# Routing each tile as its logits arrive, and a new order of projection blocks, selection and exponentials ahead of the first experts

## The chip, the cores and the metric

The kernel runs on one core of a Trainium2 chip (trn2). The metric is the device time of one execution in microseconds (us), the median of several runs. Engines: PE (TensorE, matrix products), DVE (VectorE), ACT (ScalarE), POOL (GpSimd) and SP (SyncE, which here only issues DMA).

## The reference, cut to what matters

The layer works on 256 prompt rows and 64 sample rows of 1024 numbers. A mixer (pooling, a gated MLP with a spatial product, and an output product) gives `h`. Then comes a mixture of experts: a router picks one group of four, and the two best of the eight experts in it.

```python
g_logits = (x @ w_rg + b_rg).astype(jnp.float32)
g_prob = jax.nn.softmax(g_logits, axis=-1)
_, g_idx = lax.top_k(g_logits, 1)
e_logits = (x @ w_re + b_re).astype(jnp.float32).reshape(N, N_EXPERT_GROUPS, EXPERTS_PER_GROUP)
e_sel = jnp.take_along_axis(e_logits, g_idx[:, :, None], axis=1)[:, 0]
e_val, e_idx = lax.top_k(e_sel, TOP_K_INNER)
e_w = jax.nn.softmax(e_val, axis=-1) * jnp.take_along_axis(g_prob, g_idx, axis=1)
...
for e in range(N_EXPERTS):
    h = jax.nn.silu(x @ w_eg[e]) * (x @ w_eu[e])
    out = out + combine[:, e:e + 1] * (h @ w_ed[e]).astype(jnp.float32)
```

Last comes a per-layer embedding: `h = h + (p @ w_ple) * sigmoid(rmsnorm(h) @ w_ple_gate)`, and a final norm. There are 32 experts with three matrices of 2 MB each (1024 x 512 twice, 512 x 1024), 201 MB in all, and everything is float32.

## The kernel before, in words

The 320 rows are three tiles of 128, 128 and 64 (`TILES`, `ROWS`). Each engine has its own hand-written program; semaphores tie them together (`wait_ge`, `then_inc`), and `link` makes a DVE instruction wait for the one before it. An engine runs its program strictly in the written order.

**Router.** For each tile DVE adds the mixer's product to `h` (`add_mixed`), ACT and DVE work out the inverse root of the norm (`inverse_root`), PE transposes `h` (`turn_h`), DVE copies the result (`copy_turned`) and PE makes the 36 logits (`logits`). When all three tiles' logits are there, DVE finds for all tiles at once the group, then the two experts, and writes a 0/1 table `memb` of members. PE turns `memb` into places by products with a triangular matrix (the counts, into the bank `PLACES`): the place of a token in its expert's list.

**Slots.** Each expert has 48 slots. DVE compares places with slot numbers (`choose`), which gives a 0/1 selection `sel`; PE multiplies it by the token numbers (`pick_slots`) and gets which token each slot holds. `pick_slots(q, 0)` does this for the first pair of experts alone, so that POOL can start the first gather of rows (`xg<-hn_rows`); `pick_slots(q, 1)` does all 16 pairs, and `all_slots` reads the result. `place_weights` puts the routing weights of the last pair into `comb_t`, which PE turns (`turn_weights`) and ACT copies (`comb`).

**PLE blocks.** `ple_product(n)`, n = 0 to 5, are the six blocks of `p @ w_ple`. They are put where PE would wait otherwise; `copy_ple(n)` on ACT takes them out of PSUM.

**Experts.** Sixteen pairs of experts, one pair a round (`step`), each of 12 units (`u`): half a matrix of 2 MB. For a unit ACT rounds most of the weights to a high part (`high_w`, in the page `hi<-ring`), DVE subtracts to get the low part (`low_w`, `ring_low<-ring,hi`), and PE multiplies both (`multiply`). An even unit has 2048 columns that way, an odd one 1536 and one block that PE takes whole. The gathered rows are transposed (`turn_x`) and split in the same way (`high_x`, `low_x`). When two units of a buffer of the ring are done, SP loads the next matrix into it (`load_slots`, semaphore `unit_done`). Round 0 (`n == 0`) leaves out units 4 and 5 and has its own order on ACT, DVE and PE; there the turned weights stand ahead of unit 2. ACT's `comb` copy stands ahead of the copy `gu` of the first gate product; unit 7's high part needs the buffer of unit 3 and so the end of unit 3.

## Time and profile before

| | us |
|---|---|
| median of 3 runs | 671.9 (671.47 to 671.96) |
| the profiled execution | 671.71 |
| its span | 669.5 |
| PE busy | 645.4 (96%) |
| DVE busy | 548.2 (82%) |
| ACT busy | 480.4 (72%) |
| POOL busy | 143.1 (21%) |

The span goes from the first to the last instruction; the profiled execution's own time is 2.2 us longer. A busy PE is not a PE at its peak. The DMA engines moved 237.71 MB, at 355 GB/s on average. The granted clock of PE was 0.995 of full speed over the span.

### The profile page before, as it was taken

What the parts mean: (1) busy time and instruction counts of PE and PEld (TensorE: products, weight loads), DVE (VectorE), ACT (ScalarE), POOL (GpSimd) and SP (SyncE); (2) the same over time, 40 slices, a digit from 0 to 9 for tenths busy, and PEclk for the clock granted to TensorE, in tenths of its full rate; (3) what the DMA queues carried; (4) which work ended last, traced back from release to release, by engine and by line L of the source; (5) the groups of instructions that cost most, each with busy time, mean ns of one, the idle gap of its engine ahead of it and who ended that gap; (6) DMA issues with size and microseconds to landing.
All of it is one profiled execution on the core that took longest, in us unless ns stands there. A gap on an engine that the chain in (4) does not pass through costs nothing.

```text
span 669.5 us, 8763 instructions
## 1 busy us (share of the span) xinstructions
PE 645.4 (96%) x2861; PEld 450.2 (67%) x2861; DVE 548.2 (82%) x580; ACT 480.4 (72%) x458; POOL 143.1 (21%) x149
## 2 busy tenths in 40 slices
PE   9999999799999999999999999999999999998995
PEld 4567544376777787777778777777777777775342
DVE  3258123679999999999999999999899998998644
ACT  3210201659989898898989898988899898984443
POOL 4000000313151331314144141413223131311000
PEclk9999999899999999999999999999999999999998
DMA  9987933579899999999999999999999999998301
GB/s 295 388 290 290 397 136 140 173 296 364 326 390 427 428 429 427 428 428 426 428 425 430 426 428 428 426 430 426 431 424 428 425 428 429 428 379 295 133 17 63
DMA packets 32337, 237.71 MB, mean 355 GB/s; under 512 B 8924, under 2 KB 10268, under 8 KB 19509
## 3 DMA queue, kind: packets, MB, share of 16 engines
q1 hardware_dynamic: 26589, 231.33, 84.7%
q0 software_dynamic: 4624, 5.08, 2.2%
q10 hardware_dynamic: 1104, 1.05, 0.5%
q8 instruction: 11, 0.18, 0.1%
q14 instruction: 9, 0.07, 0.0%
HBM read 233.14 MB, written 14.17 MB: 369 GB/s over the span
## 4 chain that ended last, share of the span: by engine, by line
PE 67%; DMA 13%; DVE 9%; issue 5%; ACT 4%; DVEq 0%; POOL 0%; ACTq 0%; POOLq 0%; SPq 0%
PE ps L934 14%; PE ps L935 14%; DMA ring<-in_w_eu_dram 9%; PE ps L937 7%; DVE ring_low L1655 6%; PE ps L948 5%; PE ps L845 5%; PE ps L1046 5%; ACT hi L1182 3%; DMA ring<-in_w_eg_dram 3%; PE ps L712 3%; PE ps L751 3%; PE ps L758 3%; PE ps L745 3%; PE ps L881 1%
## 5 line engine op out<-in xcount | busy, mean ns | idle before, releaser
L1655 DVE TENSOR_TENSOR ring_low<-ring,hi 128x1536 fp32r<-128x1536 f32 (+1 forms) x189 | 373.6, 2016 | 15.4 <-ACT hi L1182 14.5
L1182 ACT ACTIVATE hi<-ring 128x1536 fp32r<-128x1536 f32 (+1 forms) x189 | 315.1, 1700 | 28.6 <-DMA ring<-in_w_eg_dram 8.6
L934 PE MATMUL ps<-hi,xr 128*128 128x512 f32 x444 | 194.5, 438 | 1.2 <-DVE ring_low L1655 1.2
L935 PE MATMUL ps<-ring_low,xr 128*128 128x512 f32 x441 | 172.9, 392 | 0.0
L653 POOL DMA_INDIRECT moe_rows<-yo,cur x30 | 57.5, 1915 | 293.7 <-DVE yo L1635 293.7
L934 PEld LDWEIGHTS ps<-hi,xr 128*128 128x128 f32 x444 | 83.4, 188 | 30.6 <-issue 10.9
L935 PEld LDWEIGHTS ps<-ring_low,xr 128*128 128x128 f32 x441 | 83.1, 188 | 26.3 <-issue 10.5
L934 PE MATMUL ps<-hi,hr 128*128 128x512 f32 x224 | 94.3, 421 | 6.7 <-DVE hr L1666 5.6
L935 PE MATMUL ps<-ring_low,hr 128*128 128x512 f32 x224 | 87.8, 392 | 0.0
L1190 ACT ACTIVATE gu<-ps 128x512 f32<-128x512 f32 x64 | 70.6, 1103 | 3.8 <-PE ps L937 3.8
L948 PEld LDWEIGHTS ps<-fold,gu 128*128 128x128 f32 x512 | 61.0, 192 | 12.1 <-ACT gu L1190 7.7
L937 PE MATMUL ps<-ring,xz 128*128 128x512 f32 x126 | 64.3, 592 | 0.0
L948 PE MATMUL ps<-fold,gu 128*128 128x48 f32 x512 | 61.2, 273 | 0.9 <-ACT gu L1190 0.7
L934 PEld LDWEIGHTS ps<-hi,hr 128*128 128x128 f32 x224 | 42.1, 188 | 26.2 <-DVE ring_low L1655 9.6
L935 PEld LDWEIGHTS ps<-ring_low,hr 128*128 128x128 f32 x224 | 42.2, 189 | 8.6 <-issue 0.9
L1165 ACT ACTIVATE yo<-ps 64x1024 f32<-64x1024 f32 x30 | 30.7, 1023 | 14.1 <-PE ps L937 13.8
L635 POOL DMA_INDIRECT xg<-hn_rows,cur x17 | 34.4, 2025 | 23.3 <-POOL cur L627 14.0
L1635 DVE TENSOR_TENSOR yo<-ps,yo 64x1024 f32<-64x1024 f32 x30 | 36.5, 1218 | 0.5
L845 PE MATMUL ps<-ring,mixT 128*128 128x512 f32 (+1 forms) x96 | 35.5, 596 | 0.0
L1046 PE MATMUL ps<-ring,nT 128*128 128x512 f32 (+1 forms) x96 | 35.1, 595 | 0.0
L937 PE MATMUL ps<-ring,h 128*128 128x512 f32 x64 | 32.7, 592 | 0.0
L937 PEld LDWEIGHTS ps<-ring,xz 128*128 128x128 f32 x126 | 23.7, 188 | 5.4
(246 smaller groups left out, 549.2 us busy)
## 6 DMA issues: line engine op xcount, KB each, us to landing
ring<-in_w_eu_dram SPq DMA_DIRECT2D x32, 2048.0 KB, 18.4
ring<-in_w_eg_dram SPq DMA_DIRECT2D x31, 2048.0 KB, 17.2
ring<-in_w_ed_dram SPq DMA_DIRECT2D x31, 2048.0 KB, 17.7
ring<-in_w_in_dram SPq DMA_DIRECT2D x2, 2048.0 KB, 17.9
ring<-in_w_out_dram SPq DMA_DIRECT2D x2, 2048.0 KB, 22.4
ring<-in_w_ple_gate_dram SPq DMA_DIRECT2D x2, 2048.0 KB, 9.9
moe_rows<-xg SPq DMA_DIRECT2D x1, 2560.0 KB, 8.6
more_rows<-xg SPq DMA_DIRECT2D x1, 2560.0 KB, 15.3
```

Source lines behind the costliest of these rows:

```text
L635: nc.gpsimd.indirect_dma_start(xg[:, :], None, hn_rows, bass.IndirectOffsetOnAxis(cur[:, 0:1].bitcast(U32), 0), bounds_check=NT - 1, oob_i ...
L653: nc.gpsimd.indirect_dma_start(rows, bass.IndirectOffsetOnAxis(cur[0:SLOTS, 1 + e:2 + e].bitcast(U32), 0), yo[mine, :], None, bounds_check ...
L845: last = mm(ps[at_half(t, half), h_bank[t] + half, :], mixT[:, k, t * P:t * P + r], w, start=k == 0, stop=k == KC - 1)
L934: mm(out, parts, hi(n, u)[:, cut], start=begin, stop=False)
L935: done = mm(out, parts, lo(n, u)[:, cut], start=False, stop=end)
L937: done = mm(out, z, raw(n, u)[:, cut], start=begin, stop=end)
L948: done = mm(p_t[:, c, j, :], gu[:, c, j, :], fold[:, :], start=True, stop=True)
L1046: done = mm(ps[at_half(t, half), 2 * t + half, :], nT[:, k, t * P:t * P + r], w, start=k == 0, stop=k == KC - 1)
L1182: acti(hi(n, u), raw(n, u)[:, 0:split(u)], ACT.Copy).then_inc(hi_ready, counted(u, first, last))
L1190: acti(gu[:, c, :, :].rearrange("p j q -> p q j"), p_gu[:, c, :].rearrange("p (q j) -> p q j", j=4), ACT.Copy).then_inc(gu_copied, 1)
L1635: V.tensor_tensor(y, out[mine, :, :], y, ALU.add).then_inc(y_added, 1)
L1655: V.tensor_tensor(lo(n, u), raw(n, u)[:, 0:split(u)], hi(n, u).bitcast(F32), ALU.subtract).then_inc(lo_ready, counted(u, first, last))
```

## The change

- DVE: the routing is cut into `route_group(t)` and `route_expert(t)`, each for one tile. Tile 0 is routed whole after its own logits, tile 1 gets its group then and its experts after the inverse root of tile 2, and tile 2 is routed last. The group's and the experts' work is written with fewer instructions per tile (a fused comparison and sum makes `memb`).
- The first pair has its own small place and selection (`first_place`, `first_sel`, in the `spacer` buffer), each made by one DVE instruction; the whole of `place` and its spread copy come behind the first pick.
- PE: the counts of tiles 0 and 1 come first, then one PLE block instead of three, then the other counts; blocks 1 to 3 follow the first pick, and blocks 4 and 5 become one group of products on two halves of the array (`ple_last_product`), behind `turn_x`. `pick_slots(0, 1)` moves ahead of unit 2, `turn_weights` from ahead of unit 2 to ahead of unit 3.
- DVE in round 0: `low(0, 1)`, `low_x(0)`, `choose(0, PAIRS)`, `low(2, 3)`, `all_slots`, `place_weights` instead of `choose(1, PAIRS)`, `low(0)`, `low_x(0)`, `low(1)`, `all_slots`, `place_weights`, `low(2)`, `low(3)`. The small operations on the weights (`s_g` to `cw`) move into `place_weights`.
- ACT: the two exponentials move from the front of the row to ahead of `high(6)`, and the copies of PLE blocks stand in other places.

```diff
@@ PE
-                if t == TILES - 1:
-                    pe.wait_ge(lg_f, t)
+                need(pe, lg_f, t)
...
-            for n in range(3):
-                ple_product(n)
-            pe.wait_ge(memb_s, 1)
             pe.wait_ge(const_s, 4)
...
+            pe.wait_ge(memb_s, TILES - 1)
+            count_members(0)
+            count_members(1)
+            ple_product(0)
+            pe.wait_ge(memb_s, TILES)
+            count_members(2)
+            count_members(TILES).then_inc(pos_s, 1)
...
+            def ple_last_product():
+                t = TILES - 1
+                pe.wait_ge(ple_f, 2 * t)
+                for k in range(2):
+                    for half in range(2):
+                        done = mm(ps[at_half(t, half), ple_bank[2 * t + half], :], pT[:, k, t * P:t * P + NS],
+                                  w_ple_sb[:, k, half * BLOCK:(half + 1) * BLOCK], start=k == 0, stop=k == 1)
+                done.then_inc(ple_s, 2)
...
                     if isinstance(n, int) and n == 0 and u == 2:
+                        pick_slots(q, 1)
+                    if isinstance(n, int) and n == 0 and u == 3:
                         turn_weights()
...
                 pick_slots(q, 0)
                 if isinstance(q, int):
-                    ple_product(3)
-                    ple_product(4)
+                    for n in range(1, 4):
+                        ple_product(n)
                     pe.wait_ge(most_r, 1)
                 turn_x(q * ROUNDS)
-                pick_slots(q, 1)
                 if isinstance(q, int):
-                    ple_product(5)
+                    ple_last_product()
+                else:
+                    pick_slots(q, 1)
@@ ACT
                     high(0)
                     copy_ple(0)
+                    high(1)
                     copy_ple(1)
-                    high(1)
+                    high(2)
                     copy_ple(2)
                     copy_ple(3)
-                    high(2)
-                    copy_ple(4)
                     act.wait_ge(pads, 1)
                     high_x(n)
                     high(3)
+                    copy_ple(4)
                     copy_ple(5)
+                    weight_exponents()
                     high(6)
@@ DVE
+            def route_group(t):
                 dve.wait_ge(lg_s, t + 1)
                 r = ROWS[t]
+                for out, a, b in ((grp[0:r, t, 0:NG], 0, NG), (lg_all[0:r, t, :], 0, NG + NE)):
+                    last = V.scalar_tensor_tensor(
+                        out=out, in0=ps[0:r, LOGIT_ROWS, t * (NG + NE) + a:t * (NG + NE) + b],
+                        scalar=stat[0:r, 11, t:t + 1], in1=b_row[0:r, a:b], op0=ALU.mult, op1=ALU.add)
+                last.then_inc(lg_f, 1)
+                dve.wait_ge(lg_f, t + 1)
+                link(V.max(out=group_top[:, t, :], in_=grp[:, t, :]))
+                link(V.max_index(g_u[:, t, :], group_top[:, t, :], grp[:, t, :]))
+                link(V.tensor_copy(g_n[:, t, 0:1], g_u[:, t, 0:1]))
+                link(V.tensor_scalar(pen[:, t, :], e_row[:, 0:NG], g_n[:, t, 0:1], 1.0, ALU.is_equal, ALU.subtract))
+                link(V.scalar_tensor_tensor(out=groups(em)[:, t],
+                                            in0=pen[:, t, :].unsqueeze(2).to_broadcast([P, NG, NE // NG]), scalar=BIG,
+                                            in1=groups(le)[:, t], op0=ALU.mult, op1=ALU.add))
+            def route_expert(t):
+                r = ROWS[t]
+                link(V.max(out=top[:, t, :], in_=em[:, t, :]))
+                link(V.max_index(top_u[:, t, :], top[:, t, :], em[:, t, :]))
+                link(V.tensor_copy(top_n[:, t, 0:2], top_u[:, t, 0:2]))
+                link(V.tensor_scalar(oh1[:, t, :], e_row[:, :], top_n[:, t, 0:1], None, ALU.is_equal))
+                V.scalar_tensor_tensor(out=memb[0:r, t, :], in0=e_row[0:r, :], scalar=top_n[0:r, t, 1:2],
+                                       in1=oh1[0:r, t, :], op0=ALU.is_equal, op1=ALU.add).then_inc(memb_s, 1)
...
                 copy_turned(t)
+                route_group(t)
+                if t == 0:
+                    route_expert(t)
             add_mixed(TILES - 1)
             copy_turned(TILES - 1)
             inverse_root(TILES - 1).then_inc(rinv_s, 1)
+            route_expert(TILES - 2)
             dve.wait_ge(rinv_s, 1)
+            route_group(TILES - 1)
+            route_expert(TILES - 1)
...
+            link(V.tensor_tensor(first_place.rearrange("p (t e) d -> p t e d", t=TILES),
+                                 tmp[:, :, 0:2].unsqueeze(3).to_broadcast([P, TILES, 2, 2]),
+                                 places[:, :, 0:2].unsqueeze(3).to_broadcast([P, TILES, 2, 2]), ALU.add))
...
             first_slots(0, link)
+            V.tensor_tensor(place[:, :, :], tmp, places, ALU.add)
...
-                    choose(1, PAIRS)
-                    low(0)
+                    low(0, 1)
                     low_x(0)
-                    low(1)
+                    choose(0, PAIRS)
+                    low(2, 3)
                     all_slots(0, link)
                     place_weights()
-                    low(2)
...
-                if not last:
+                if not (last or (isinstance(n, int) and n == 0)):
                     low(3)
```

Two places show what the diff alone doesn't. On PE, from the last tile's logits to the first unit of the experts, before (L862 is a logit product, L881 a PLE block, L892 and L895 the counts, L906 a pick, L712 a transpose):

```order
L862 MATMUL ps<-rt,nT 64x36 x7
L881 MATMUL ps<-w_ple_sb,ple 128x512 [waits half_copied,transposes_copied,w_ple_in]
L881 MATMUL ps<-w_ple_sb,ple 128x512 x5
L892 MATMUL ps<-win 128x32 [waits consts_ready,members_ready]
L892 MATMUL ps<-win 128x32 x5
L895 MATMUL ps<-win 128x32 x3
L906 MATMUL ps<-tok,win 128x3 [waits selection_ready]
L906 MATMUL ps<-tok,win 128x3 x2
L881 MATMUL ps<-w_ple_sb,ple 128x512 x2
L881 MATMUL ps<-w_ple_sb,ple 64x512 [waits ple_copied]
L881 MATMUL ps<-w_ple_sb,ple 64x512
L712 MATMUL ps<-ident,xg 128x112 [waits x_gathered,most_ready]
```

The same place of the changed kernel (L866 logits, L884 and L894 PLE blocks, L901 counts, L923 picks, L717 transposes):

```order
L866 MATMUL ps<-rt,nT 64x36 x7
L901 MATMUL ps<-win 128x32 [waits members_ready,consts_ready]
L901 MATMUL ps<-win 128x32 x2
L884 MATMUL ps<-w_ple_sb,ple 128x512 [waits half_copied,transposes_copied,w_ple_in]
L884 MATMUL ps<-w_ple_sb,ple 128x512
L901 MATMUL ps<-win 128x32 [waits members_ready]
L901 MATMUL ps<-win 128x32 x5
L923 MATMUL ps<-tok,spacer 128x2 [waits selection_ready]
L923 MATMUL ps<-tok,spacer 128x2 x2
L884 MATMUL ps<-w_ple_sb,ple 128x512 x6
L717 MATMUL ps<-ident,xg 128x112 [waits x_gathered,most_ready]
L894 MATMUL ps<-w_ple_sb,ple 64x512 [waits ple_copied]
```

Each row here is one matmul as written; the trace has two instructions for a float32 one. Ahead of the last counts stand now one block (two rows' worth of products) instead of three, and three blocks instead of two stand between the first pick and the gathered rows' transposes; the large pick is gone from behind them.

On DVE, from the first gather's row numbers to low part 6, before (L1567 selection, L1655 low parts, L1627 residual of x, L1601 and L1603 the weights' small operations, L1617 the weights' placement):

```order
L1601 TENSOR_REDUCE win<-win 128x3 [waits group_exp,most_ready]
L1567 TENSOR_TENSOR win<-win 128x1920 [waits w_out_done,rows_normed,v_stored,vector_chain]
L1567 TENSOR_TENSOR win<-win 128x1920 x2
L1655 TENSOR_TENSOR ring_low<-ring,hi 128x2048 [waits hi_ready]
...
L1627 TENSOR_TENSOR xr<-ps,xr 128x8x48
L1655 TENSOR_TENSOR ring_low<-ring,hi 128x1536 [waits hi_ready]
L1585 TENSOR_SCALAR win<-ps 128x16 [waits slots_picked]
...
L1617 TENSOR_TENSOR win<-win 128x128 x2
L1655 TENSOR_TENSOR ring_low<-ring,hi 128x2048 [waits hi_ready]
L1655 TENSOR_TENSOR ring_low<-ring,hi 128x1536 [waits hi_ready]
L1655 TENSOR_TENSOR ring_low<-ring,hi_first 128x2048 [waits hi_ready]
```

And of the changed kernel (L1693 low parts, L1665 residual, L1591 selection, L1615 slots, L1641 the weights' small operations, L1655 placement):

```order
L1693 TENSOR_TENSOR ring_low<-ring,hi 128x2048 [waits rows_normed,w_out_done,hi_ready,v_stored,vector_chain]
L1693 TENSOR_TENSOR ring_low<-ring,hi 128x1536 [waits hi_ready]
L1665 TENSOR_TENSOR xr<-ps,xr 128x8x48 [waits x_high]
L1665 TENSOR_TENSOR xr<-ps,xr 128x8x48
L1591 TENSOR_TENSOR win<-win 128x2048 x3
L1693 TENSOR_TENSOR ring_low<-ring,hi 128x2048 [waits hi_ready]
L1693 TENSOR_TENSOR ring_low<-ring,hi 128x1536 [waits hi_ready]
L1615 TENSOR_SCALAR win<-ps 128x16 [waits slots_picked]
...
L1641 TENSOR_REDUCE win<-win 128x3 [waits group_exp]
...
L1655 TENSOR_TENSOR win<-win 128x128 x2
L1693 TENSOR_TENSOR ring_low<-ring,hi_first 128x2048 [waits hi_ready]
```

The large selection now stands behind the residual of x, and two more low parts and the small operations on the weights stand ahead of the weights' placement.

## Rows read from the trace of the kernel before

**Rows 1.** Stretches of the span: us, busy time by engine, PE clock, DMA share, GB/s

```profile
172.00:174.00 2.00, 2.00 (x8) 1.12 (x7) 2.00 (x2) 2.00 (x2) 0.00 (x0) 1.00 0.45 184
200.00:360.00 160.00, 160.00 (x752) 123.74 (x751) 157.92 (x119) 146.47 (x127) 44.60 (x33) 1.00 1.01 427
380.00:560.00 180.00, 175.59 (x809) 131.45 (x808) 170.69 (x132) 159.72 (x137) 46.25 (x36) 1.00 1.01 428
```

**Rows 2.** Timeline of SP's queue: start, duration of the issue, what is loaded

```profile
120.95 1.18 SPq L484 DMA_DIRECT2D ring<-in_w_eu_dram  x1
...
147.43 0.33 SPq L461 DMA_DIRECT2D ring<-in_w_eu_dram  x1
...
174.00 0.33 SPq L461 DMA_DIRECT2D ring<-in_w_eu_dram  x1
```

**Rows 3.** The chain that ended last, 118 to 134 us: start, us, what

```profile
119.79 7.04 PE ps L881 x12
...
127.16 0.26 DVE place L1559
...
127.45 0.27 DVE win L1575
...
127.74 0.51 DVE win L1567 x3
...
129.96 3.71 DMA xg<-hn_rows,cur
```

**Rows 4.** Timeline of DVE, 118 to 130 us: start, us, instruction, idle before it

```profile
118.94 0.15 DVE L1479 RECIPROCAL stat<-stat 64x1 f32<-64x1 f32 x1 [0.27 <-ACT stat L1126]
119.90 0.25 DVE L1489 SCALAR_TENSOR_TENSOR win<-ps,stat,b_row 64x36 f32<-64x36 f32 x1 [0.81 <-PE ps L862]
...
124.51 0.07 DVE L1553 MEMSET win<- 64x16 uint32 x1
...
128.75 0.15 DVE L1579 TENSOR_TENSOR cur<-win,ps 128x1 int32<-128x1 f32 x1
...
129.23 0.17 DVE L1601 TENSOR_REDUCE win<-win 128x3 f32<-128x12 f32 x1
```

**Rows 5.** Timelines of DVE and PE, 130 to 148 us, rows in order of time

```profile
130.24 3.29 DVE L1567 TENSOR_TENSOR win<-win 128x1920 bf16<-128x1920 bf16 x3
...
135.87 1.93 PE L881 MATMUL ps<-w_ple_sb,ple 128*64 128x512 f32 x4
...
135.90 1.02 DVE L1627 TENSOR_TENSOR xr<-ps,xr 128x384 fp32r<-128x384 f32 x2 [0.17 <-ACT xr L1147]
...
137.73 0.50 PE L934 MATMUL ps<-hi,xr 128*128 128x512 f32 x1
...
138.51 0.17 DVE L1585 TENSOR_SCALAR win<-ps 128x16 f32<-128x16 f32 x1
...
140.70 3.95 DVE L1655 TENSOR_TENSOR ring_low<-ring,hi 128x2048 fp32r<-128x2048 f32 x2
...
141.96 0.58 PE L712 MATMUL ps<-ident,win 128*128 128x128 f32 x3
...
143.04 0.50 PE L934 MATMUL ps<-hi,xr 128*128 128x512 f32 x1 [0.49 <-DVE ring_low L1655]
...
144.57 2.28 DVE L1655 TENSOR_TENSOR ring_low<-ring,hi_first 128x2048 fp32r<-128x2048 f32 x1
```

**Rows 6.** Timeline of ACT, 123 to 148 us

```profile
123.75 1.89 ACT L1182 ACTIVATE hi<-ring 128x2048 fp32r<-128x2048 f32 x1
...
147.43 1.11 ACT L1190 ACTIVATE gu<-ps 128x512 f32<-128x512 f32 x1 [3.33 <-PE ps L937]
```

**Rows 7.** Two stretches around the router, columns as in the first group

```profile
115.30:119.80 4.50, 2.26 (x27) 2.04 (x25) 2.18 (x5) 2.52 (x5) 2.37 (x1) 1.00 0.55 237
119.90:123.20 3.30, 3.30 (x5) 1.24 (x6) 2.99 (x26) 1.97 (x3) 0.42 (x2) 0.50 0.67 149
```

**Rows 8.** DMA issues between 120 and 124 us: KB each, us from issue to landing

```profile
ring<-in_w_eu_dram SPq DMA_DIRECT2D x1, 2048.0 KB, 8.5
```

More of the change, by code:

```diff
@@ L878, in ple_product @@
                     pe.wait_ge(half_f, 1)
-                need(pe, ple_f, n - 1 if n > 3 else 0)
                 for k in range(2):
@@ L883, in ple_product, with count_members @@
                 done.then_inc(ple_s, 1)
-            for n in range(3):
-                ple_product(n)
-            pe.wait_ge(memb_s, 1)
-            pe.wait_ge(const_s, 4)
-            for t in range(TILES):
-                for c in range(t + 1):
-                    mm(ps[:, PLACES, t * NE:(t + 1) * NE], before if c == t else ones_b, memb[:, c, :],
-                       start=c == 0, stop=c == t)
-            for c in range(TILES):
-                last = mm(ps[:, PLACES, TILES * NE:(TILES + 1) * NE], ones_b, memb[:, c, :],
-                          start=c == 0, stop=c == TILES - 1)
-            last.then_inc(pos_s, 1)
+            def ple_last_product():
[6 more added lines that the diff above has]
+                done.then_inc(ple_s, 2)
+            def count_members(t):
+                for c in range(min(t + 1, TILES)):
+                    last = mm(ps[:, PLACES, t * NE:(t + 1) * NE], before if c == t else ones_b, memb[:, c, :],
+                              start=c == 0, stop=c == min(t, TILES - 1))
+                return last
+            pe.wait_ge(const_s, 4)
+            pe.wait_ge(memb_s, TILES - 1)
[5 more added lines that the diff above has]
+            count_members(TILES).then_inc(pos_s, 1)
             def pick_slots(q, n):
@@ L904, in pick_slots @@
                     for t in range(TILES):
-                        both = sel[:, t, 2 * i:2 * i + 2, :].rearrange("p e s -> p (e s)")
-                        last = mm(ps[:, bank, 3 * i:3 * i + 3], both, tok[:, t, :],
-                                  start=t == 0, stop=t == TILES - 1)
+                        both = sel[:, t, 2 * i:2 * i + 2, :]
+                        if isinstance(q, int) and n == 0:
+                            both = first_sel[:, 2 * t:2 * t + 2, :]
+                        last = mm(ps[:, bank, 3 * i:3 * i + 2 + n], both.rearrange("p e s -> p (e s)"),
+                                  tok[:, t, 0:2 + n], start=t == 0, stop=t == TILES - 1)
                 last.then_inc(idx_s, 1)
@@ L1137, in copy_ple @@
                 act.wait_ge(ple_s, n + 1)
[L1138 removed]
+                acti(ple[0:ROWS[t], t, half * BLOCK:(half + 1) * BLOCK], ps[at_half(t, half), ple_bank[n], :],
                      ACT.Copy).then_inc(ple_f, 1)
@@ L1501, in _ @@
                 copy_turned(t)
-            dve.wait_ge(b_in, 32)
-            dve.wait_ge(lg_s, TILES - 1)
-            for t in range(TILES - 1):
-                read_logits(t)
-            link(V.memset(lg_all[:, TILES - 1, :], 0.0))
-            link(V.memset(grp[:, :, NG:8], -BIG))
+                route_group(t)
+                if t == 0:
+                    route_expert(t)
             add_mixed(TILES - 1)
@@ L1524, in _ @@
-            link(V.tensor_copy(grp[:, :, 0:NG], lg))
-            for t in range(TILES):
-                last = V.max(out=top[:, t, :], in_=grp[:, t, :])
-            link(last)
-            for t in range(TILES):
-                last = V.max_index(g_u[:, t, :], top[:, t, :], grp[:, t, :])
-            link(last)
-            V.tensor_tensor(grp_x, grp[:, :, 0:NG], bc(top[:, :, 0:1], NG), ALU.subtract).then_inc(ex_in, 1)
-            link(V.tensor_copy(g_n, g_u))
-            link(V.tensor_tensor(pen, numbers[:, :, 0:NG], bc(g_n[:, :, 0:1], NG), ALU.is_equal))
@@ L1536, in _ @@
-            link(V.tensor_scalar(pen, pen, -1.0, BIG, ALU.add, ALU.mult))
-            for t in range(TILES):
-                last = V.tensor_tensor(groups(em)[:, t], groups(le)[:, t],
-                                       pen[:, t, :].unsqueeze(2).to_broadcast([P, NG, NE // NG]), ALU.add)
-            link(last)
-            for t in range(TILES):
-                last = V.max(out=top[:, t, :], in_=em[:, t, :])
-            link(last)
-            for t in range(TILES):
-                last = V.max_index(top_u[:, t, :], top[:, t, :], em[:, t, :])
@@ L1562, in choose, with choose_first @@
+            def choose_first():
+                n, two = 2 * TILES, HALF // 2
+                V.tensor_tensor(first_sel.rearrange("p a (s d) -> p a s d", d=2),
+                                slot_no.rearrange("p (s d) -> p s d", d=2).unsqueeze(1).to_broadcast([P, n, two, 2]),
+                                first_place.unsqueeze(2).to_broadcast([P, n, two, 2]), ALU.is_equal).then_inc(sel_r, 1)
             def choose(a, b):
@@ L1570, in choose, with spread_places @@
                 last.then_inc(sel_r, 1)
+            def spread_places():
+                return V.tensor_copy(place_b, place[:, :, :].unsqueeze(3).to_broadcast([P, TILES, NE, 2]))
             def first_slots(q, step):
                 dve.wait_ge(iota_s, q + 1)
-                step(V.tensor_copy(place_b, place[:, :, :].unsqueeze(3).to_broadcast([P, TILES, NE, 2])))
-                choose(0, 1)
+                if isinstance(q, int):
+                    choose_first()
+                else:
+                    step(spread_places())
+                    choose(0, 1)
                 dve.wait_ge(idx_s, 2 * q + 1)
```

74 lines of the change are left out of this document (36 added, 38 removed).

## The prediction

> **What bounds the kernel now.** I read the long stretches first. From 200 to 360 us PE is busy all the time and the DMA engines are full; from 380 to 560 PE is busy 175.6 of 180 us, with DMA as full as before [rows 1]. So the expert loop is first held by PE and then by the stream of weights. The last short stretch in which DMA is clearly not full is around 172 to 174 us, with a share of 0.45 [rows 1]; it ends when the queue issues the load of 174.00, which had waited for PE [rows 2]. All later loads queue up behind one another. From this I take that a shift of PE's work around 147 to 174 us passes one for one to the end, since loads are issued when PE frees a slot, and that a load that only starts earlier before 165 us gives nothing: DMA is idle again afterwards.
>
> Then the chain of waits through the routing. PE finishes the last router product at 119.79 and runs twelve pieces of the PLE projection (three blocks) for 7.04 us; the counts, the place, its spread, the first selection and the pick follow; the gather takes 3.71 us from 129.96 and lands at 133.67 [rows 3]. DVE had the member table at 124.58, over 2 us before PE could count it [rows 4]. After the gather comes the part that decides: units 0 and 1, the turned weights at 141.96, unit 2 which waits 0.49 us for DVE, and unit 3 [rows 5]. ACT then waits 3.33 us for the end of unit 3, at 147.43, and starts the next high part from there [rows 6]. The SP queue issues the next load of this slot at 147.43 as well [rows 2]. So the end of unit 3 is the time to follow; I call it T3, 147.4 before.
>
> **The change, step by step.** *Routing.* DVE routes tiles 0 and 1 in gaps: tile 0 takes 12 instructions at about 0.2 us (five dependent ones took 1.01 us, from 129.23 to 130.24 [rows 4]), 2.4 us, in the long wait for PE's next product; the group part of tile 1 takes about 1.6 us before the last product is done. They cost nothing there. The expert part of tile 1 stands behind the inverse root that ends at 119.09 [rows 4]: five operations and an extra load for the index, 1.1 us, to 120.2. That is 0.3 us later than the logits of the last tile were read before (119.90). Tile 2 then needs 1.6 + 1.1 us, to 122.9, against 124.58 before [rows 4].
>
> *PE up to the pick.* It waits from 119.8 for tile 1's members until 120.25, counts, and starts one PLE block of four pieces at 120.45. In this stretch the granted clock is 0.50, the lower level of 1.2 GHz [rows 7]; twelve pieces in 7.04 us [rows 3] are some four at 0.85 us, up to 123.27 where the clock comes back, and eight at 0.43. So the block ends near 123.6, the remaining counts near 123.9, against 127.06: 3.15 us earlier. Place, spread and selection were 0.26 + 0.27 + 0.51 us [rows 3]; a first place of twelve numbers (0.17) and one selection of 384 numbers (about 0.30, between a 128-wide 0.17 and a 1920-wide 1.10) save another 0.55. The gather's rows are ready at 125.15 against 128.90 [rows 4], and it lands at 129.9 against 133.67. The last rows of hn were stored in time for the high part that ACT starts at 123.75 [rows 6], so that wait does not hold it.
>
> *Up to unit 0.* PE runs three blocks, 12 x 0.427 = 5.1 us, from 124.8 to 129.95: as long as the gather. They no longer cover more than it. Transposes end at 130.9. ACT has one high part more and three copies to do before them: from 123.75, high parts and copies of 1.9 + 0.5 + 1.4 + 0.5 + 1.8 + 1.0 us end at 130.9, just in time. The residual of x was ready at 136.92 [rows 5]; now at 133.05, with 2.1 us behind the transposes as before. Units 0 and 1, from 137.73 to 141.96 before [rows 5], end 4.6 us earlier, at 137.35. The PLE block that follows the transposes has eight pieces on half the array; four took 1.93 us [rows 5], so 1.9 to 3.9 us. Even 3.9 delays only units 0 to 2, which, as the next step shows, wait for DVE anyway.
>
> *Where the gain goes.* The large selection (3.29 us for 1920 columns x 3 [rows 5]) lay under the gather. Now DVE does two low parts there and the selection, 3.29 x 2048/1920 = 3.5 us, behind the residual of x. The turned weights, which moved from ahead of unit 2 to ahead of unit 3, need it all: selection 3.5, low parts 2 and 3 from 140.70 to 144.57 = 3.87, slots and weights' placement from 138.51 to 140.70 = 2.19 [rows 5], and the five small operations on the weights, 1.01 [rows 4], which moved behind the slots: 10.6 us. From 133.05 that is 143.7, against 140.75 before. The exponentials need no time on this path: ACT has them, table load included, near 137. Unit 2 is done at 133.05 + 3.5 + 2.2 + 1.9 = 140.7, after which PE has 3.0 us with nothing to do. Then transposes of 0.6 and unit 3 of 2.4 us (unit 2 and 3 took 4.4 from 143.04 [rows 5]): T3 = 146.75, 0.65 us earlier. Low part 6, at 144.57 before [rows 5], starts 0.9 us earlier and isn't missed.
>
> *Gather against load.* The weights' load issued at 120.95 lands 8.5 us later, 129.45 [rows 2, 8]. The gather used to run after it; now it starts at 126.2. Free of contention it costs nothing; at worst it runs wholly after the load, 129.45 + 3.71 = 133.2, 3.3 us late. Its data need the engines only from about a microsecond after its start, in the load's last part, so I take 0.5. The Trainium skill (DMA: Bandwidth & Descriptors, "Queues, rings and completion order") says each DMA engine takes turns between queues one packet at a time; by that rule the gather, with few packets, would wait for a few of the load's and not for all, the low end. T3 is then 147.25, 0.15 us early.
>
> *The clock.* PE's clock fell to 0.50 at about 119.8, after a stretch of 4.5 us in which PE was busy 2.26 us with short products [rows 7]. The new wait of 3.0 us ahead of unit 3 has still less work around it. If the clock falls, the transposes and unit 3 start at half speed: at most the stretch of some 3.4 us in which it stayed low the last time, which costs half of that, 1.7 us; at least 0, if it falls late or not at all. I take 0.9, about the middle: only 3 us of work stand ahead of T3, and the fall may come late in it. The Trainium skill (TensorE: Matmul & The Clock Gate, "The HAM clock gate") has the throttled state as default and activity as what releases it, which speaks against a change that leaves PE waiting; no row here shows a wait of this kind between dense products.
>
> Sum: -0.65 + 0.5 + 0.9 = +0.75 us. The profiled execution took 671.71 in all (span 669.5), so 672.5 on its own scale; the median of the runs is 671.9, 0.2 above it, which gives 672.65. I forecast 672.6.
>
> **Rivals.** *The clock stays up* (0.25): the same chain, T3 at 147.25 and 671.7 us. For it: between 380 and 560 us PE waits 4.4 us in all, and the granted clock stays at 1.00 [rows 1]. *Slower through the gather* (0.17): if the gather takes the full 3.3 us, DVE's chain starts that much later, and with the clock's 0.9 the end is at 671.9 - 0.65 + 3.3 + 0.9 = 675.4; at half of this 673.8. It decides from a delay of 1.1 us over no contention with the clock's cost, or 2.0 without. Against it: the load is almost through. *Faster* (0.13): the work that is early, the 3.8 us at the gather, reaches the end. For this the turned weights must not hold unit 3: DVE's 10.6 us would have to be shorter, or DMA, whose loads of slot 0 and of the second buffer go out about 4 us earlier, would have to stay full from then on. Full gain 671.9 - 3.8 = 668.1; a third of it 670.6. Against it: DVE's rows sum up with hardly a gap, and DMA has room at 172 us [rows 1].
>
> **How the numbers follow.** The forecast, DVE's row and a fall of the clock, has 0.45. What a measurement here can tell from no change is about 0.2%, 1.3 us. The forecast lies inside it from 671.6 to 673.2 and beyond it with the gather's or the clock's upper price: same 0.36, slower 0.09. The clock rival is same 0.22, faster 0.03. The gather rival is slower 0.17, the fast one faster 0.13. Together faster 0.16, same 0.58, slower 0.26. The range reaches to a fifth of the full gain and, above, to half of the gather's price: 670.9 to 673.9.
>
> **What would show it.** In the new profile the gather's landing near 130.4; PE with one wait of about 3 us for DVE right ahead of the three transposes of the weights; these at about 144; the first activation of the hidden part behind unit 3 at about 147.2 if the clock holds and 148 if not; the granted clock of that stretch. The load at 174.00 should be shifted by what the end is shifted by. I am wrong if the wait ahead of unit 3 is short, if PE's first block after the gather stands well after 134, or if the end does not follow T3.

## The result: slower by 0.45%, outside the forecast range

The changed kernel takes 674.8 us (median of 7 runs, 673.67 to 676.86); the kernel before took 672.0 in the same session (7 runs, 671.47 to 672.88). The ratio is 1.0045, interval 1.0034 to 1.0057. The forecast was 672.6, range 670.9 to 673.9, with 0.58 on no change and 0.26 on slower. The profiled execution took 675.15 us, with a span of 672.9 and a mean granted clock of 0.986.

The stretches that answer to [rows 1] read as before, with PE and DMA at the same shares: the loss is not made there. Columns: stretch, length, then busy us and (instructions) of PE, PEld, DVE, ACT and POOL, PE's granted clock, DMA share, GB/s.

```profile
118.50:128.00 9.50, 8.70 (x31) 4.12 (x30) 7.15 (x32) 4.92 (x4) 2.41 (x13) 0.50 0.71 255
145.60:149.00 3.40, 3.40 (x10) 2.52 (x9) 1.79 (x1) 1.42 (x2) 0.00 (x0) 0.51 0.22 65
200.00:360.00 160.00, 160.00 (x750) 123.44 (x749) 157.77 (x122) 146.15 (x126) 43.08 (x32) 1.00 1.01 427
380.00:560.00 180.00, 175.39 (x808) 131.34 (x808) 169.84 (x132) 160.03 (x137) 44.19 (x36) 1.00 1.01 427
```

The first two rows are new. Before, the clock was at 0.50 in one short stretch, 3.4 us long [rows 7]. Now it is at its lower level (1.2 of 2.4 GHz) from 118.2 to 128.4, and again from 145.5 to 148.9, which is the transposes of the weights and most of unit 3.

The SP queue carries the loss to the end. The last two rows answer to 147.43 and 174.00 of [rows 2]:

```profile
130.24 0.33 SPq L508 DMA_DIRECT2D second<-in_w_eg_dram  x1
139.19 0.33 SPq L466 DMA_DIRECT2D ring<-in_w_eg_dram  x1
149.91 0.33 SPq L466 DMA_DIRECT2D ring<-in_w_eu_dram  x1
176.51 0.33 SPq L466 DMA_DIRECT2D ring<-in_w_eu_dram  x1
```

They are 2.48 and 2.51 us later than before. The two profiles' spans differ by 3.4 us, so another 0.9 came behind these loads, within the scatter of that part (below). The two loads above them went out earlier than before, and that gave nothing.

**A ruler for single profiles.** Executions differ by 1.5 us in when the routing begins, so I measure from A, the end of the last addition to `h`. Before it is 116.74, in the changed kernel 115.30 + 0.61 = 115.91, the second of these rows of its chain of waits (start, us, what):

```profile
114.62 0.68 DVE h L1494
115.30 0.61 DVE h L1496
```

Units count from zero, and T3 is the issue of the load that the end of unit 3 lets go. T3 - A is 30.7 us before and 34.0 after: +3.3, in one profile of each, where the medians differ by 2.8. The control at the end of the experiments has 34.3 for the same kernel, so a few tenths between two such values show nothing. The rest of the span, behind T3, lies between 521.7 and 523.2 us in thirteen of the fourteen profiles of this study (the exception is told with its experiment), with no order in it that follows the edits.

**The routing.** The same chain, up to the residual of x (answers to [rows 3, 5]):

```profile
117.83 1.64 PE ps L866 x16
119.56 0.24 PE ps L901 x3
119.80 3.63 PE ps L884 x4
123.43 0.17 PE ps L901 x6
123.70 0.18 DVE spacer L1575
123.90 0.37 DVE spacer L1582
124.31 0.24 PE ps L923 x3
124.56 7.25 PE ps L884 x12
131.81 0.78 PE ps L717 x8
132.92 0.77 ACT xr L1170 x2
133.72 1.02 DVE xr L1665 x2
```

L866 is the router, L901 the counts, L884 the PLE blocks, L923 the pick, L717 the transposes. One block of four pieces now takes 3.63 us, and the three blocks behind the pick 7.25 us. The gather had landed by 130.24, when the load queued behind it went out, but the transposes begin at 131.81, behind the blocks: in the changed kernel it is PE's covering work, at half speed, that holds the residual, and not the gather.

**Round 0.** DVE's row from the residual to the placed weights, the part that the forecast added up (timeline; start, us, engine, line, operation, idle time before):

```profile
134.66 3.49 DVE L1591 TENSOR_TENSOR win<-win 128x2048 bf16<-128x2048 bf16 x3
138.06 3.96 DVE L1693 TENSOR_TENSOR ring_low<-ring,hi 128x2048 fp32r<-128x2048 f32 x2
141.93 0.17 DVE L1615 TENSOR_SCALAR win<-ps 128x16 f32<-128x16 f32 x1
143.01 0.17 DVE L1641 TENSOR_REDUCE win<-win 128x3 f32<-128x12 f32 x1
144.49 0.69 DVE L1655 TENSOR_TENSOR win<-win 128x128 f32<-128x128 bf16 x3
```

PE ahead of and in unit 3, and ACT behind it:

```profile
145.34 0.81 PE L717 MATMUL ps<-ident,win 128*128 128x128 f32 x3 [2.81 <-DVE win L1655]
146.67 0.63 PE L952 MATMUL ps<-ring_low,xr 128*128 128x512 f32 x1
148.80 1.08 PE L954 MATMUL ps<-ring,xz 128*128 128x512 f32 x2
149.92 1.10 ACT L1213 ACTIVATE gu<-ps 128x512 f32<-128x512 f32 x1 [2.26 <-PE ps L954]
```

PE waits 2.81 us for the placed weights, and the products behind the wait take 0.63 us where those of unit 0, in the same trace at the full clock, take 0.39 to 0.40.

### The profile page after: what moved, and what is told of

Read it like the earlier page. It is cut to its first block, busy times and chain, and to the rows that moved or that the text cites. A ratio compares the mean times of both kernels' runs of the same rounds, so it can differ in the third digit from the quotient of the medians.

```text
span 672.9 us, 8773 instructions
## 1 busy us (share of the span) xinstructions
PE 648.0 (96%) x2861; PEld 451.7 (67%) x2861; DVE 551.5 (82%) x591; ACT 480.6 (71%) x458; POOL 137.0 (20%) x149
## 4 chain that ended last, share of the span: by engine, by line
PE 66%; DMA 12%; DVE 12%; issue 6%; ACT 4%; DVEq 0%; POOL 0%; ACTq 0%; SPq 0%; POOLq 0%
PE ps L951 14%; PE ps L952 13%; DMA ring<-in_w_eu_dram 9%; DVE ring_low L1693 7%; PE ps L954 7%; PE ps L965 5%; PE ps L850 5%; PE ps L1066 5%; DMA ring<-in_w_eg_dram 3%; PE ps L717 3%; PE ps L756 3%; PE ps L763 3%; PE ps L750 3%; ACT hi L1205 2%; PE ps L884 2%
## 5 line engine op out<-in xcount | busy, mean ns | idle before, releaser
L1693 DVE TENSOR_TENSOR ring_low<-ring,hi 128x1536 fp32r<-128x1536 f32 (+1 forms) x189 | 373.7, 2017 | 18.5 <-ACT hi L1205 17.8
L951 PEld LDWEIGHTS ps<-hi,xr 128*128 128x128 f32 x444 | 83.7, 189 | 30.7 <-issue 11.3
L1188 ACT ACTIVATE yo<-ps 64x1024 f32<-64x1024 f32 x30 | 30.7, 1023 | 13.8 <-PE ps L954 13.4
L640 POOL DMA_INDIRECT xg<-hn_rows,cur x17 | 31.8, 1870 | 19.5 <-POOL cur L632 14.0
## 6 DMA issues: line engine op xcount, KB each, us to landing
ring<-in_w_eu_dram SPq DMA_DIRECT2D x32, 2048.0 KB, 18.7
```

What stands on the lines that cost most here:

```text
L640: nc.gpsimd.indirect_dma_start(xg[:, :], None, hn_rows, bass.IndirectOffsetOnAxis(cur[:, 0:1].bitcast(U32), 0), bounds_check=NT - 1, oob_i ...
L951: mm(out, parts, hi(n, u)[:, cut], start=begin, stop=False)
L1693: V.tensor_tensor(lo(n, u), raw(n, u)[:, 0:split(u)], hi(n, u).bitcast(F32), ALU.subtract).then_inc(lo_ready, counted(u, first, last))
```

## The experiments

Each was compared with the kernel before in five rounds. Ratios are to the kernel before.

### The clock in unit 3 alone

```
 if isinstance(n, int) and n == 0 and u == 3:
+    keep_warm(3, 4)      # three dummy products of 512 columns, bank 4
     turn_weights()
```

> The changed kernel with three dummy products (512 columns, about 2.6 us at full clock) put ahead of the turned weights at unit 3, in the stretch in which PE waits 2.8 us for DVE. Clock theory: the granted clock does not fall at 145.5, the three transposes and unit 3 take 3.0 instead of 4.6 us, and the kernel is 1.6 us faster than the changed one: 673.2, still slower than before. Rival (DVE's new row alone sets the end of unit 3 and the low clock there is hidden): no change, 674.8.

672.5 us (11 runs, 671.79 to 673.77), ratio 1.0013 [1.0004, 1.0022]: about two thirds of the loss is gone, 0.7 us more than expected. The dummies fill the wait, and the transposes behind them run at full speed:

```profile
141.56 2.74 PE L730 MATMUL ps<-ident 128*128 128x512 f32 x6
144.52 0.61 PE L717 MATMUL ps<-ident,win 128*128 128x128 f32 x3 [0.22 <-DVE win L1656]
147.61 0.33 SPq L466 DMA_DIRECT2D ring<-in_w_eu_dram  x1
```

T3 - A is 30.65. In this profile the early low stretch was short too (120.3 to 123.8), so a part of the 3.4 us by which T3 - A falls isn't this edit's: with the same instructions up to there as in the changed kernel, the three blocks behind the pick take 5.40 us and the residual of x is ready 17.0 us behind A, not 18.8. The mean clock says that most runs were not so: it is 0.995 in the profiled one and 0.989 to 0.991 in the other ten. Yet the profiled one took 672.34 us, in the middle of the others (671.79 to 673.77). The times of this kernel don't show what the early low stretch costs.

### The wait for the weights taken out of unit 3

```
-if isinstance(n, int) and n == 0 and u == 3:
+if isinstance(n, int) and n == 0 and u == 6:
     turn_weights()
```

> The changed kernel with the turned weights ahead of unit 6 instead of ahead of unit 3, so that unit 3 no longer waits for the weights' placement. If the wait at unit 3 with the fall of the clock that follows is what costs, unit 3 ends near 143.5 instead of 149.9, ACT then waits for the turned weights until about 146 and starts the next high part near 149 at the latest, 1.8 us or more earlier than in the changed kernel: 671.5 to 673. If DVE's total of work sets the pace whatever stands where, it stays within 0.5 us of the changed kernel: 674.3 to 675.3.

673.2 us (12 runs, 670.73 to 675.72), ratio 1.0020 [1.0006, 1.0034]. The runs fall in two groups, 670.7 to 672.3 and 674.0 to 675.7. The forecast was 671.5 to 673. T3 - A drops to 26.96, but the stretch behind it grows to 524.84 us, the exception named above. ACT sets the pace there:

```profile
144.88 0.44 ACT L1253 ACTIVATE comb<-ps 128x320 f32<-128x320 f32 x1 [6.48 <-PE ps L717]
146.97 6.48 ACT L1205 ACTIVATE hi<-ring 128x1536 fp32r<-128x1536 f32 x4
```

Unit 3 no longer waits for the weights, but ACT comes to the copy of the turned weights late, with its four high parts behind it: the load that follows T3 goes out 10.45 us after it instead of 6.79. Of the 7.0 us by which T3 - A falls, the span keeps 4.4, and the median less. In this profile the early low stretch was short (119.8 to 123.2), and the clock fell again from 147.1 to 150.5, behind a wait of PE of 1.59 us. Part of the loss, not all, comes back, and this run alone doesn't tell how much of it was the clock.

### The clock in the routing alone

```
+keep_warm(1, 6)
 turn_h(2)
+mm(ps[:, 6, 0:2*P], ident, ident.to_broadcast([P, 2, P]), start=True, stop=True)
 logits(2)
```

> The changed kernel with one dummy product of 512 columns ahead of the last tile's transposes and one of 256 columns ahead of its logits, both in waits of PE for DVE. Clock theory: the granted clock does not fall at 118, the PLE blocks take 5.1 instead of 7.3 us, the residual of x is ready about 2.3 us earlier or more, and since everything from there to the end of unit 3 follows it, the kernel is about 2.3 us faster: 672.5. Rival (the low clock there is hidden under the gather): no gain, and up to 0.3 us lost to the dummies, 674.8 to 675.1.

673.2 us (12 runs, 669.66 to 675.66), ratio 1.0012 [0.9996, 1.0029]. The median hides two groups that the clock of each run separates: the six with 0.995 to 0.997 took 669.7 to 672.8 us, the six with 0.986 to 0.990 took 673.7 to 675.7. The profiled one is of the second kind: the clock was low from 119.6 to 129.8 and again from 146.9 to 150.3, T3 - A 34.43. None of the changed kernel's 13 executions had more than 0.989, so the dummies raise the chance that the clock stays and don't ensure it; between the groups' middles lie 3.5 us.

### The old order of round 0 in the changed kernel

```
 DVE round 0
-low(0, 1); low_x(0); choose(0, PAIRS); low(2, 3); all_slots; place_weights
+choose(0, PAIRS); low(0); low_x(0); low(1); all_slots; place_weights; low(2, 3)
 PE
-pick_slots(q, 1) ahead of unit 2, turn_weights() ahead of unit 3
+pick_slots(q, 1) behind turn_x, turn_weights() ahead of unit 2
```

> The changed kernel with round 0 of DVE and PE in the old order: whole selection first, then low part 0, residual of x, low part 1, slots and weights, low parts 2 and 3; the large pick behind the transposes of the gathered rows, the turned weights ahead of unit 2. The routing by tiles, the new PLE order and ACT's row stay. If the new row order is the main cause, the selection is hidden under the gather again, the weights are placed near 140, unit 3 ends about 146 and the kernel takes 671 to 672. If the clock in the PLE blocks is the main cause, it stays above 673.5.

671.3 us (12 runs, 670.31 to 675.29), ratio 0.9993 [0.9980, 1.0005]: the whole loss is gone, and nothing is won. The clock still fell from 117.4 to 127.6 in the profile. T3 - A is 31.24, with two waits of PE in the way, both ahead of unit 2:

```profile
140.23 0.61 PE L717 MATMUL ps<-ident,win 128*128 128x128 f32 x3 [0.86 <-DVE win L1652]
142.34 0.50 PE L951 MATMUL ps<-hi,xr 128*128 128x512 f32 x1 [1.50 <-DVE ring_low L1690]
146.76 0.33 SPq L466 DMA_DIRECT2D ring<-in_w_eu_dram  x1
```

Before, unit 2 waited 0.49 us [rows 5]. Here it is 2.36, for the weights, whose small operations now stand in this row, and for low part 2 behind them. The exponentials, which this edit leaves in the new place, hold these weights: DVE's small operations wait 1.07 us for them, behind ACT's table load:

```profile
136.37 1.28 ACT L1151 ACT_TABLE_LOAD   x1
137.91 0.17 DVE L1638 TENSOR_REDUCE win<-win 128x3 f32<-128x12 f32 x1 [1.07 <-ACT win L1151]
```

In the changed kernel they were done by 137.8, 5 us before DVE came to ask for them. So the later weights and the slow PLE blocks, whose residual of x is ready 18.7 us behind A, eat up the earlier routing here.

### The clock everywhere

The two edits with dummies together, and one dummy of 256 columns behind the last counts.

```
 count_members(TILES).then_inc(pos_s, 1)
+mm(ps[:, 6, 0:2*P], ident, ident.to_broadcast([P, 2, P]), start=True, stop=True)
```

> The changed kernel with the dummy products of both earlier runs (ahead of the last tile's transposes and logits, and ahead of the turned weights), and one more of 256 columns between the counts and the first pick. Clock theory: executions in which the clock does not fall become the rule; the granted clock is 0.995 or more, and the median lies at 670.0 to 671.5, as the high-clock executions of the run with router dummies (669.7 to 672.8) less what unit 3 gains. Rival (the order itself is slower, clock or not): 672.5 or more, as with the dummies ahead of unit 3 alone.

671.7 us (12 runs, 670.50 to 674.43), ratio 0.9996 [0.9986, 1.0005]. This lies between the two forecasts, 670.0 to 671.5 and 672.5 or more. In the profile the clock never fell in the routing or in round 0:

```profile
118.00:129.00 11.00, 8.89 (x39) 3.88 (x37) 8.99 (x34) 7.09 (x6) 3.24 (x21) 1.00 0.66 238
129.00:150.00 21.00, 19.73 (x129) 13.29 (x129) 15.30 (x27) 13.53 (x19) 1.25 (x2) 1.00 0.73 255
```

and the same blocks as above take

```profile
119.21 1.95 PE L887 MATMUL ps<-w_ple_sb,ple 128*128 128x512 f32 x4
122.86 5.40 PE L887 MATMUL ps<-w_ple_sb,ple 128*128 128x512 f32 x12
142.78 0.61 PE L717 MATMUL ps<-ident,win 128*128 128x128 f32 x3 [0.23 <-DVE win L1661]
```

5.40 us instead of 7.39 in the timeline. A is 115.44 and the load goes out at 145.87, T3 - A is 30.43: 0.26 under the kernel before. The forecast had -0.15 for the case without a fall ahead of unit 3, and its terms come out too: the residual of x is ready 16.75 us behind A (forecast 16.8) and the weights are placed 10.46 us behind it (10.6). The way there differs. With these blocks done at 128.3, PE waits 0.81 us for the gathered rows, and their transposes end at 130.0, 0.1 us before ACT is free. So the gather and ACT hold the residual together. ACT's row of high parts and copies runs from 122.95, when the last rows of hn are stored, to the high part of x, done at 131.1:

```profile
122.95 1.91 ACT hi L1211
131.17 1.02 DVE xr L1671 x2
```

A clock that holds gave about 2 us at the residual in this profile. The clock doesn't make the two orders equal: the kernel before with dummies (below) has a T3 - A of 29.83 and takes 2.2 us less.

### Old round 0 and the clock in the routing

The old order of round 0, with the dummies of the router and of the counts.

```
+keep_warm(1, 6)
 turn_h(2)
+mm(...)      # 256 columns, bank 6, ahead of logits(2) and behind the last counts
```

> The changed kernel with round 0 in the old order and the router dummies, with the one between counts and pick. If the old round 0 lets the earlier gather through and the clock holds, 669.5 to 670.5, faster than the kernel before by 1.5 to 2.4 us. If the gain is lost in DVE's row whatever the order, 671 to 672.

A miss: 672.8 us (12 runs, 670.68 to 675.14), ratio 1.0004 [0.9989, 1.0019]. The profile has T3 - A 29.61, yet half of the runs took 673.4 to 675.1 with clocks of 0.989 to 0.993, the others 670.7 to 672.2 with 0.993 to 0.996. The two edits don't add up. The exponentials hold the weights here too: DVE waits 1.07 us for them.

### The kernel before with the same dummies

```
+keep_warm(1, 6)
 turn_h(2)
+mm(...)      # 256 columns, bank 6
 logits(2)
```

> The kernel before with the two router dummies and nothing else. Its clock was low for 3.4 us there, at four pieces of a PLE block; if the dummies prevent it, the three blocks end 1.7 us earlier, and DVE's members at 124.58 then hold the counts: at most 1.7 us faster, 670.2 to 671.0. If the fall is not prevented, 671.9 to 672.2.

669.5 us (5 runs, 668.53 to 671.46), ratio 0.9956 [0.9943, 0.9969], clocks 0.995 to 0.998: faster than both kernels, and 0.7 us under the lower end of its forecast (670.2). The low stretch in the routing is gone; in this profile one came later:

```profile
115.00:130.00 15.00, 13.19 (x63) 6.34 (x60) 10.47 (x56) 10.68 (x15) 4.34 (x9) 1.00 0.66 243
130.00:150.00 20.00, 18.60 (x120) 12.40 (x119) 15.78 (x22) 11.22 (x13) 4.46 (x17) 0.91 0.70 241
```

The blocks ahead of the counts take 5.42 us in the timeline, where the chain before had 7.04 [rows 3]. T3 - A is 29.83, with unit 3 ending at

```profile
146.75 0.33 SPq L461 DMA_DIRECT2D ring<-in_w_eu_dram  x1
```

### The old place of the PLE blocks

```
+for n in range(3): ple_product(n)       # ahead of all counts
-ple_product(0)                          # between the counts (the wait between them goes to their front)
-for n in range(1, 4): ple_product(n)    # behind the pick
+ple_product(3)
```

> The changed kernel with three PLE blocks ahead of the counts again, and one behind the pick, instead of one and three; all else as changed. Three dense blocks in a row should bring the clock back after one low stretch (3.4 us instead of 10.3), but the pick comes about 2.5 us later. Clock theory: the residual of x is ready about when it was in the changed kernel, within 1 us, and the wait at unit 3 with its fall stays: 674 to 675.5. If the long low clock in the blocks were the main loss by itself, it would be 672.5 or less.

675.0 us (5 runs, 674.16 to 676.53), ratio 1.0045 [1.0032, 1.0058]: no difference to the change. The early low stretch is short, as expected (118.1 to 121.5). But the gather lands 1.9 us later counted from A (16.21 against 14.33), and late in the wait of 3.28 us that PE has there the clock falls instead (131.7 to 138.6):

```profile
132.11 1.72 PE L717 MATMUL ps<-ident,xg 112*128 112x112 f32 x8 [3.28 <-DMA xg<-hn_rows,cur]
133.77 3.68 PE L894 MATMUL ps<-w_ple_sb,ple 128*64 128x512 f32 x8
146.92 0.61 PE L717 MATMUL ps<-ident,win 128*128 128x128 f32 x3 [1.48 <-DVE win L1654]
```

L894 took 1.94 us in the changed kernel. The fall at unit 3 that was expected isn't there: behind a wait of 1.48 us, the transposes and unit 3 take 3.09 us. The time is the same by another way, then, and not because PLE blocks cost nothing.

### One dummy more in the kernel before

```
 ple_product(3)
 ple_product(4)
+keep_warm(1, 6)
```

> The kernel before with the two router dummies and one of 512 columns more behind PLE block 4, in PE's wait for the gathered rows, where the clock fell in the profile of the kernel with two dummies. Clock theory: 668.5 to 669.5, as its best executions, and less scatter. Rival: the third dummy gains nothing, 669.3 to 670.

Beside the dummies of the router: 669.6 us (6 runs, 668.99 to 671.58), ratio 0.9960 [0.9947, 0.9973]. It adds nothing to them. The profiled execution is the slowest (671.58 us, clock 0.994): the clock was low from 118.9 to 122.3, so the router's dummies don't ensure the clock in this kernel either. The other five had 0.997 or 0.998.

### The new order of round 0 alone in the kernel before

```
-choose(1, PAIRS); low(0); low_x(0); low(1); all_slots; place_weights; low(2); low(3)
+low(0, 1); low_x(0); choose(1, PAIRS); low(2, 3); all_slots; place_weights
 PE: pick_slots(q, 1) to ahead of unit 2, turn_weights() to ahead of unit 3
```

> The kernel before with the new order of round 0 alone: low parts 0 and 1 ahead of the residual of x, the selection behind it, then low parts 2 and 3, slots and weights; the large pick ahead of unit 2 and the turned weights ahead of unit 3. Routing, PLE blocks and exponentials as before. From the residual of x at 136.92, selection 3.3, low parts 3.9, slots and placement 2.2, transposes 0.6 and unit 3 2.4 us give the end of unit 3 at 149.3, 1.9 us late, and 3.5 us late if the clock falls in the wait ahead of unit 3: 673.8 to 675.4. If the order of round 0 is not what costs, 671.9 to 672.6.

675.0 us (6 runs, 674.43 to 676.23), ratio 1.0044 [1.0030, 1.0058]. This part alone gives the whole loss of the change.

DVE's row:

```profile
137.07 3.29 DVE L1570 TENSOR_TENSOR win<-win 128x1920 bf16<-128x1920 bf16 x3
140.27 3.95 DVE L1658 TENSOR_TENSOR ring_low<-ring,hi 128x2048 fp32r<-128x2048 f32 x2
145.71 0.70 DVE L1620 TENSOR_TENSOR win<-win 128x128 f32<-128x128 bf16 x3
```

and PE behind it:

```profile
146.56 0.61 PE L712 MATMUL ps<-ident,win 128*128 128x128 f32 x3 [1.82 <-DVE win L1620]
148.06 0.63 PE L935 MATMUL ps<-ring_low,xr 128*128 128x512 f32 x1
149.34 1.90 PE L937 MATMUL ps<-ring,xz 128*128 128x512 f32 x2
```

The residual of x is ready 20.1 us behind A, as before, and DVE's row adds 9.3 to the placed weights. From the transposes to the end of unit 3 it takes 4.7 us (146.56 to 151.27); in the kernel with dummies everywhere it was 3.1 (142.78 to 145.87), with the clock up. So of the 3.6 us that T3 - A grew by (34.30), some 2.0 are DVE's order and 1.6 the clock, which fell behind a wait of PE of 1.82 us.

### A mixture

Tile routing, old round 0, exponentials and the small operations on the weights early, two PLE blocks on either side of the last counts and the pick, and the dummies.

```
 ple_product(0)
+ple_product(1)
 pe.wait_ge(memb_s, TILES)
...
-for n in range(1, 4):
+for n in range(2, 4):
     ple_product(n)
+keep_warm(1, 6)
```

> A version from what was found: routing by tiles, round 0 in the old order, exponentials and the small operations on the weights early again, two PLE blocks ahead of the last counts and two behind the pick, and dummies ahead of the last transposes, the last logits, the pick and the gathered rows. Rows of the first gather ready 2 us earlier than in the kernel before with dummies, unit 3 ends 1.0 to 1.4 us earlier relative to the last addition to h: 668.0 to 668.8. If DVE's work alone sets the end of unit 3, the same 669.5 as the kernel before with dummies.

670.4 us (12 runs, 668.68 to 672.42), ratio 0.9974 [0.9960, 0.9987]. T3 - A is 28.65, 1.2 under the kernel before with dummies, but the time is not below that kernel's. The forecast of T3 held and that of the time missed, by 1.6 us from its upper end: eleven of the twelve runs had clocks of 0.991 to 0.996, and the profile has a low stretch from 131.6 to 135.0.

### The changed kernel once more

It was run unedited with the last group, as its control.

```
(no edit)
```

> The changed kernel itself, unedited, on the same chip as the others, to see how far its executions lie apart and whether the clock is always low as long: 673.7 to 676.9 as in its first seven executions, granted clock 0.986 to 0.989.

675.1 us (6 runs, 674.62 to 675.37), ratio 1.0042 [1.0030, 1.0055], clock 0.986 to 0.987, T3 - A 34.28, the same two low stretches (119.1 to 129.3 and 146.4 to 149.8).

## Why the prediction was wrong

All times from A, in us; the forecast's column is its own step less 116.74, with the 0.5 for the gather from its landing on and the 0.9 for the clock in T3.

| | before | forecast | measured |
|---|---|---|---|
| counts done | 10.3 | 7.2 | 7.7 |
| gather landed | 16.9 | 13.7 | 14.3 |
| residual of x ready | 20.2 | 16.8 | 18.8 |
| weights placed | 24.0 | 27.5 | 29.3 |
| T3 | 30.7 | 31.4 | 34.0 |

**Tile routing: right.** The members of tile 2 and the small place come as added up. The gather landed 2.6 us earlier than before instead of 3.2.

**The gather against the load: right.** It took 4.2 us against 3.71 [rows 3], the 0.5 that was taken. The rival with 3.3 us fell. The load landed at 128.6, 2.6 us into the gather. Which of the two had the engines in between was not tried out, and the gather's 144 packets are not few beside the load's, as the forecast had it.

**The clock up to the pick, and behind it: this step failed.** "PE up to the pick" has the clock come back at 123.27 as in the trace of before, and "Up to unit 0" has the three blocks in 5.1 us at full speed. The return was copied from the trace of before, and in the changed kernel's profile the low stretch lasted until 128.4. The one block took 3.63 us instead of the 3.15 of the forecast, the three blocks 7.25 instead of 5.1. Since they no longer cover the gather but outlast it, this goes straight to the residual: 2.0 us late, 0.7 of it before the gather landed. With the clock up, the same blocks took 5.40 us in the kernel with dummies everywhere, and its residual of x was ready at 16.75: the 2.0 us are the clock's.

Why it stayed low is open. The change breaks one block of twelve pieces into four pieces, light counts, a wait and then twelve pieces, and that order had 10.2 us of low clock in three profiles (the changed kernel twice, old round 0). But it had 3.4 us in two others (dummies at unit 3, the weights turned ahead of unit 6), in which PE's instructions up to there are the same. So the order allows the long stretch and doesn't by itself bring it.

**DVE's row: right.** Forecast 10.6 us from the residual to the placed weights, measured 10.46; the wait ahead of the transposes 3.0 and 2.81. The forecast named it as the place where the gain goes, and the new order alone in the kernel before repeats it.

**The clock's price at unit 3: too small, inside its bounds.** The term was +0.9 between 0 and 1.7. From the transposes to T3 it took 4.57 us against 3.09 with the clock up: 1.5, near the upper bound; another 0.14 us went by between the last weight and the transposes, which the sum had left out.

So the sum +0.75 should have been +3.3: the clock's term is 2.0 short in the routing, where it was taken to cost nothing new, and 0.6 short in unit 3; the 0.14 of issue and DVE's row, 0.14 shorter, cancel. Two slips of the forecast are small beside that: its own rows give 146.65 for the T3 that it calls 146.75, and the 1.0 us of gain that its range allows is a quarter of 3.8, not a fifth. The sign of the sum holds, and so does the mechanism in round 0: its new order alone gives the whole loss, and the loss is gone without it. The earlier routing was to pay for that order with 3.4 us at the residual, and it brought 1.4. That T3 passes one for one to the end holds within the scatter of the rest: 2.48 and 2.51 us at the two loads, 2.8 in the medians, with 0.9 more between the two profiles' spans that the loads don't carry. The upper end of the range came from the gather's price at half, a rival that didn't happen, and no case held the clock's fall in two places at once. The faster rival needed DVE's row to be shorter than its 10.6 us, and it was 10.46.

**What was not settled.** Kernels that differ from run to run in the clock they are granted (the clock in the routing alone, the weights turned ahead of unit 6, old round 0 with dummies) do so with the same instructions. Why some executions keep the clock and others don't, no run here tells. What the long low stretch of the routing costs in time is open too: 2.0 us at the residual in the traces, 3.5 between the groups of the kernel with dummies in the router alone (in whose slow profile the clock fell at unit 3 as well), but nothing clear with dummies at unit 3, and 0.3 with old round 0 (medians of four runs at 0.995 or 0.996 and of seven at 0.988 to 0.990). Nor is it shown why tile routing, which in the mixture brings T3 1.2 us forward, isn't seen in its time.

## What to carry to other kernels

Where a change leaves PE waiting or breaks a dense block into pieces, read the granted clock of each stretch and let the range hold the dense work behind it at half speed, up to the whole of it. A return of the clock in one trace is no promise: the same pieces in the same order had it back after 3.4 us in some executions here and after 10.2 in others. An operation moved from under a transfer to behind its result was paid in full here, since the engine that runs it is the one that others then wait for. Two small dummy products in the right waits were worth more than the whole reordering: the kernel before with them is the best here, 0.44% under it.

## What the runs showed that I had not expected

The clock fell behind a wait of PE of 1.82 us between dense units (new order alone), behind one of 2.81 us (the changed kernel), and behind one of 1.59 us (the weights turned ahead of unit 6), but not behind 1.48 us (the old place of the PLE blocks) and not in the kernel with the old round 0, whose waits of 0.86 and 1.50 us stand close together. In the profiles that have them, the low stretches of the routing and of round 0 last from 3.4 us [rows 7] to 10.2 us (the changed kernel, its routing). The mean granted clock of an execution is a usable sign of them: in the kernel with dummies in the router alone, 0.995 and more went with 669.7 to 672.8 us, 0.990 and less with 673.7 to 675.7. It isn't one between kernels: the new order alone took 675.0 us at 0.992.
